# Keys and values of the recurrence turned by VectorE in squares of 32 and read back as rows

### What is the reference?

```python
q = jnp.einsum('bthd,hde->bthe', xh, w_q)
k = jnp.einsum('bthd,hde->bthe', xh, w_k) * (A_HDIM ** -0.5)
v = jnp.einsum('bthd,hde->bthe', uh, w_v)
...
def _mlstm_chunk_step(carry, inp):
    C, n, m = carry
    q, k, v, li, lf = inp
    ...
    sc = jnp.einsum('bhtd,bhsd->bhts', q, k) * jnp.exp(dmat - m_row[..., None])
    dec = jnp.exp(inter - m_row)
    num = jnp.einsum('bhts,bhsv->bhtv', sc, v) + dec[..., None] * jnp.einsum('bhvk,bhtk->bhtv', C, q)
    den = jnp.sum(sc, axis=-1) + dec * jnp.einsum('bhk,bhtk->bht', n, q)
    h = num / jnp.maximum(jnp.abs(den), jnp.exp(-m_row))[..., None]
    ...
    C_new = dc[..., None, None] * C + jnp.einsum('bhs,bhsv,bhsk->bhvk', ws, v, k)
    n_new = dc[..., None] * n + jnp.einsum('bhs,bhsk->bhk', ws, k)
    return (C_new, n_new, m_new), h
```

### What was edited?

VectorE turns each tile of k and v in squares of 32 x 32 in the first stage, 512 positions at a time, into four staging buffers. SyncE stores each in four transfers, regrouped so that the DRAM tensor `kvr_d` holds v and k of a position and head as one row. In the recurrence SyncE loads one block of 128 rows per chunk and head (256 KB) into one of eight buffers. The four transposes on TensorE and ScalarE's copy of the values go away; the scaled copy of the keys reads the loaded rows. Loads and stores of the sample states are put between the row loads, and some sums on GpSimd are moved to chunks 3 and 4.

```diff
@@ -108,6 +108,7 @@
         merge_d = dram("window_outputs", [T, 3, 520])
         rr_d = dram("mlstm_rows", [NCH, H, 2, CH])
         kv_d = dram("window_key_value_rows", [3, 2, T, 512])
+        kvr_d = dram("key_value_rows", [T, H, 2, 256])
 
         ident = CST[:, C_ID:C_ID + P]
         ones = CST[:, C_ONE:C_ONE + P]
@@ -534,6 +535,37 @@
                 src = a[("w_q_a", "w_k_a", "w_v_a")[x]][0, h].rearrange("(k p) n -> p k n", p=P)
                 sp.dma_start(qkv_at(h, x).rearrange("p (k n) -> p k n", k=2), src).then_inc(qkv_loaded(h, x)[0], 16)
 
+        SQUARES = [(x, h, e, half) for x, h in ((2, 0), (1, 0), (1, 1), (2, 1), (1, 2), (2, 2), (1, 3), (2, 3))
+                   for e in range(2) for half in range(2)]
+        STAGED = [XTRA[:, 1536 + 512 * n:2048 + 512 * n] for n in range(3)] + [TRIG[:, 1040:1552]]
+
+        def squares_of_burst(n):
+
+            return range(*((0, 4), (4, 8), (8, 16), (16, 32))[n])
+
+        def square_stored(n):
+
+            name = f"squares{n % 4}_stored"
+            earlier, final = (("memory_turned", 4), ("memory_copied", 4), ("constants_loaded", 32), ("inputs_loaded", INPUTS))[n % 4]
+            return sig_after(name, earlier, final).at(64 * (n // 4 + 1))
+
+        def turn_squares(dve, n):
+
+            x, h, e, half = SQUARES[n]
+            dve.wait_ge(*read_of(f"{'qkv'[x]}{h}_{e}"))
+            if n >= 4:
+                dve.wait_ge(*square_stored(n - 4))
+            src = big(6 * h + 2 * x + e, 512 * half, 512 * (half + 1)).rearrange("p (i s) -> p s i", s=16)
+            nc.vector.transpose(STAGED[n % 4].rearrange("p (s j) -> p s j", j=32), src).then_inc(sig("blocks_turned").up(), 1)
+
+        def store_squares(sp, n):
+
+            x, h, e, half = SQUARES[n]
+            sp.wait_ge(sig("blocks_turned").sem, n + 1)
+            rows = kvr_d[512 * half:512 * (half + 1), h, 2 - x].rearrange("(i s) (e a j) -> e a i s j", s=16, e=2, a=4)
+            for q in range(4):
+                sp.dma_start(rows[e, q], STAGED[n % 4][32 * q:32 * q + 32].rearrange("p (s j) -> p s j", j=32))                    .then_inc(square_stored(n)[0], 16)
+
         def stage1_sp(sp):
             load_item(sp, "u0"), load_item(sp, "u1")
             load_qkv(sp, 0, (2,))
@@ -542,10 +574,16 @@
             load_qkv(sp, 0, (0, 1))
             for h in (1, 2):
                 load_pair(sp, h)
+                for n in squares_of_burst(h - 1):
+                    store_squares(sp, n)
                 sp.wait_ge(job_done.sem, done("k0_1" if h == 1 else "v1_1"))
                 load_qkv(sp, h, range(3))
+            for n in squares_of_burst(2):
+                store_squares(sp, n)
             sp.wait_ge(job_done.sem, done("q2_0"))
             load_qkv(sp, 3, range(3))
+            for n in squares_of_burst(3):
+                store_squares(sp, n)
 
             sp.dma_start(o["conv_s"][0, :, 0:2, :], a["state_conv"][0, :, 1:3, :]).then_inc(s_out.sem, 16)
 
@@ -727,8 +765,11 @@
                 if j < 2:
                     dve.wait_ge(*read_of(f"u{j}"))
                 elif j % 2 == 0:
+                    turns = list(squares_of_burst(j // 2 - 1))
                     for x in range(14 * (j // 2 - 1), 14 * (j // 2)):
                         product_sum_dve(dve, x)
+                        if turns and (len(turns) > 4 or x % 14 >= 3):
+                            turn_squares(dve, turns.pop(0))
                     complete(dve, j - 1)
                 ub = ub_of(j)
                 if j == 0:
@@ -755,6 +796,8 @@
             def row(i, lo=0, hi=W):
                 return WK[0:H, i * WT + lo:i * WT + hi]
 
+            for n in squares_of_burst(3):
+                turn_squares(dve, n)
 
             dve.wait_ge(*read_of("gates"))
             dve.wait_ge(sig("gate_act").sem, 3)
@@ -783,6 +826,8 @@
                                         ALU.add).then_inc(step.up(), 1)
                 dve.wait_ge(step.sem, step.n)
             m = row(5, 0, T).rearrange("h (c t) -> h c t", c=NCH)
+            for n in range(len(SQUARES) - 4, len(SQUARES)):
+                dve.wait_ge(*square_stored(n))
             nc.vector.tensor_scalar(RR[:, :, 0, :], m, -1.0, None, ALU.mult).then_inc(sig("gate_rows_ready").up(), 1)
             dve.wait_ge(sig("gate_rows_ready").sem, sig("gate_rows_ready").n)
             mp = MPV[:, 0:NCH].unsqueeze(2).to_broadcast([H, NCH, CH])
@@ -796,7 +841,17 @@
         CV = 260
         CT = WK[:, 0:2 * H * CV].rearrange("p (h k n) -> p h k n", h=H, k=2)
         BS = WK[:, 2080:5152].rearrange("p (b h x t) -> p b h x t", b=3, h=H, x=2)
-        VA = WK[:, 5152:5672].rearrange("p (b n) -> p b n", b=2)
+        def key_value_buffer(n):
+
+            at = (4 if n % 8 < 4 else 22) * W + 514 * (n % 4)
+            return BIG[:, at:at + 514]
+
+        def VA(n):
+            return key_value_buffer(n)[:, 0:257]
+
+        def KR(n):
+            return key_value_buffer(n)[:, 257:513]
+
         KW = WK[:, 5672:6184].rearrange("p (b n) -> p b n", b=2)
         DD = WK[:, 6184:6440].rearrange("p (b n) -> p b n", b=2)
         SCT = WK[:, 6440:6696].rearrange("p (b n) -> p b n", b=2)
@@ -813,6 +868,21 @@
         def turn_bank(w):
 
             return (w + 1) % 2 if w < NU - 1 else 5
+
+        def rows_loaded(n):
+
+            return sig_after(f"key_value_rows{n % 4}_loaded", f"xc{n % 4}_saved", 32).at(16 * (n // 4 + 1))
+
+        def load_key_value_rows(sp, n):
+
+            c, h = n // H, n % H
+            if n < 4:
+                sp.wait_ge(sig(f"xc{n}_saved").sem, 32)
+            else:
+                sp.wait_ge(*rows_loaded(n - 4))
+            if n >= 8:
+                sp.wait_ge(sig("update_done").sem, n - 7)
+            sp.dma_start(key_value_buffer(n).rearrange("p (x d) -> p x d", x=2)[:, :, 0:256], kvr_d[c * P:(c + 1) * P, h])                .then_inc(rows_loaded(n)[0], 16)
 
         def stage2_sp(sp):
             sp.wait_ge(sig("gate_rows_ready").sem, 2)
@@ -827,28 +897,37 @@
             sp.wait_ge(sig("conv_saved").sem, 48)
             sp.dma_start(BS[:, 0, :, 1, :], rr_d[0, :, 1, :].partition_broadcast(P))\
                 .then_inc(sig("rows0_broadcast").sem, 16)
+            sp.wait_ge(sig("sample_cols").sem, 2)
+            for n in range(len(SQUARES) - 4, len(SQUARES)):
+                sp.wait_ge(*square_stored(n))
+            for n in range(4):
+                load_key_value_rows(sp, n)
             sp.wait_ge(sig("rows_exp").sem, 2)
-            for c in range(NCH):
+
+            def broadcast_rows(c):
                 if c >= 3:
                     sp.wait_ge(sig("ct_done").sem, H * (c - 2))
-                if c >= 1:
-                    sp.dma_start(BS[:, c % 3].rearrange("p h x t -> p (h x t)"),
-                                 rr_d[c].rearrange("h x t -> (h x t)").partition_broadcast(P))\
-                        .then_inc(sig(f"rows{c % 3}_broadcast").sem, 16)
-                if c == 2:
+                sp.dma_start(BS[:, c % 3].rearrange("p h x t -> p (h x t)"),
+                             rr_d[c].rearrange("h x t -> (h x t)").partition_broadcast(P))\
+                    .then_inc(sig(f"rows{c % 3}_broadcast").sem, 16)
+
+            for n in range(H, NU):
+                if n % H == 0:
+                    broadcast_rows(n // H)
+                if n == 2 * H:
                     load_pair(sp, PF)
-                if c == 3:
+                if n == 19:
                     pair_scalars_sp(sp)
-                if c == 5:
                     sp.wait_ge(sig("states_saved").sem, 128)
                     for i in range(3):
                         pair_load(sp, i)
-                if c == 6:
-                    pair_store(sp, 0)
-                    for i in (1, 2):
-                        pair_store(sp, i)
+                load_key_value_rows(sp, n)
+                i = (n - 25) // 2
+                if n >= 25 and n % 2 == 1:
+                    pair_store(sp, i)
+                    if i >= 1:
                         pair_load(sp, i + 2)
-            for i in range(3, EARLY_STATES):
+            for i in range(4, EARLY_STATES):
                 pair_store(sp, i)
                 if i == EARLY_STATES - 1:
                     load_pair(sp, PF + 1)
@@ -879,6 +958,10 @@
                     for gi in range(2):
                         h_sum(pool, "A", gi, T1)
                     sum_pair(pool, PF)
+                if c == 3:
+                    h_sum(pool, "A", 0, T2), h_sum(pool, "A", 0, T3)
+                if c == 4:
+                    h_sum(pool, "A", 0, T4), h_sum(pool, "A", 1, T2)
                 if c == 5:
                     pair_pool(pool, 0), pair_pool(pool, 1)
                 if c == 6:
@@ -886,11 +969,7 @@
                         pair_pool(pool, i)
             for i in range(5, EARLY_STATES):
                 pair_pool(pool, i)
-            pool.wait_ge(sig("kv_turned").sem, NU - 2)
-            h_sum(pool, "A", 0, T2), h_sum(pool, "A", 0, T3)
```

(41 more changed lines are left out.)

### What did one profiled run look like?

One profiled execution on the slowest core, in us unless ns is written; L12 is line 12 of the kernel. 1 busy time (PEld: TensorE's weight loads), 2 busy tenths in 40 slices (PEclk: granted clock), 3 DMA queues, 4 the chain that ended last, 5 costly groups with the idle time before them and its releaser, 6 DMA issues.

```text
span 1721.4 us, 22718 instructions
## 1 busy us (share of the span) xinstructions
PE 1706.3 (99%) x8250; PEld 1310.3 (76%) x8250; DVE 931.7 (54%) x1886; ACT 597.5 (35%) x1473; POOL 516.4 (30%) x551
## 2 busy tenths in 40 slices
PE   9999999999999999999999999999999999999998
PEld 5577765888888888844458888888888888889643
DVE  0444423676766656563653653366436744566775
ACT  1421234565555333352331223331333134533312
POOL 0161100325222002142003552146413643222640
PEclk9999999999999999999999999999999999999999
DMA  8411111246656334450121241236224673845323
GB/s 276 140 62 68 68 45 34 70 149 162 204 176 193 100 92 135 129 220 37 62 109 46 63 132 55 93 94 170 88 83 119 175 214 111 294 153 163 125 111 111
DMA packets 230253, 212.23 MB, mean 123 GB/s; under 512 B 97023, under 2 KB 187167, under 8 KB 229750
## 3 DMA queue, kind: packets, MB, share of 16 engines
q1 hardware_dynamic: 143736, 180.87, 32.8%
q10 hardware_dynamic: 86406, 29.91, 6.8%
HBM read 170.07 MB, written 47.55 MB: 126 GB/s over the span
## 4 chain that ended last, share of the span: by engine, by line
PE 93%; DVE 3%; POOL 1%; issue 1%; ACT 1%; ACTq 0%; DVEq 0%; POOLq 0%
PE PS L3783 51%; PE PS L2601 13%; PE PS L587 4%; PE PS L2137 3%; PE PS L308 3%; PE PS L413 3%; PE PS L2175 2%; PE PS L2148 2%; PE PS L2172 2%; PE PS L952 2%; PE PS L945 1%; PE PS L911 1%; PE PS L942 1%; PE PS L599 1%; DVE WK L747 1%
## 5 line engine op out<-in xcount | busy, mean ns | idle before, releaser
L3783 PE MATMUL PS<-HT,RING 128*128 128x258 f32 (+2 forms) x1776 | 443.7, 382 | 1.5 <-issue 1.2
L3783 PEld LDWEIGHTS PS<-HT,RING 128*128 128x128 f32 x1776 | 329.4, 190 | 50.1 <-issue 5.7
L3861 ACT ACTIVATE BIG<-PS 128x256 f32<-128x256 f32 (+2 forms) x140 | 53.9, 385 | 408.5 <-PE PS L3783 404.3
L3783 PE MATMUL PS<-BIG,RING 128*128 128x258 f32 (+1 forms) x656 | 159.1, 381 | 0.0
L3783 PEld LDWEIGHTS PS<-BIG,RING 128*128 128x128 f32 x656 | 123.3, 190 | 18.1 <-issue 0.2
L3783 PE MATMUL PS<-BIG,WK 128*128 128x258 f32 (+1 forms) x448 | 113.5, 384 | 1.1 <-DVE BIG L3248 1.1
L3783 PE MATMUL PS<-HT,CST 128*128 128x256 f32 (+2 forms) x432 | 110.0, 382 | 0.1
L2601 PE MATMUL PS<-BIG 128*128 128x512 f32 x232 | 106.6, 597 | 0.5 <-DVE BIG L3966 0.5
L3783 PEld LDWEIGHTS PS<-BIG,WK 128*128 128x128 f32 x448 | 82.6, 190 | 16.0 <-issue 4.5
L3783 PEld LDWEIGHTS PS<-HT,CST 128*128 128x128 f32 x432 | 79.7, 190 | 11.8 <-DVE BIG L3960 1.2
L587 PE MATMUL PS<-WK,RING 128*128 128x344 f32 x288 | 84.3, 453 | 0.0
(11 more groups left out here) (500 smaller groups left out, 3228.9 us busy)
## 6 DMA issues: line engine op xcount, KB each, us to landing
RING<-in_w_in_a SPq DMA_DIRECT2D x14, 1024.0 KB, 6.1
WK<-in_cache_mem_kv SPq DMA_DIRECT2D x56, 256.0 KB, 5.7
RING<-in_w_kv_b SPq DMA_DIRECT2D x12, 1024.0 KB, 5.4
RING<-in_w_in_b SPq DMA_DIRECT2D x12, 1024.0 KB, 5.5
WK<-in_cache_win SPq DMA_DIRECT2D x40, 256.0 KB, 5.5
window_key_value_rows<-WK ACTq DMA_DIRECT2D x148, 64.0 KB, 2.2
RING<-in_w_mkv SPq DMA_DIRECT2D x16, 512.0 KB, 4.9
BIG<-in_x_prompt SPq DMA_DIRECT2D x16, 512.0 KB, 3.1
```

What stands on the lines that cost most here:

```text
L3783: last = nc.tensor.matmul(PS[:, bank, 0:mid - lo], weight_block(u // 2, s, k), h_block(layer_of(u), u % 2, t, k), start=(k == 0 and j not ...
L3861: nc.scalar.activation(part(u, n2 if j == 0 else n1, lo, mid), PS[:, banks(u)[0], 0:mid - lo], ACT.Copy).then_inc(sig("projections_copied" ...
```

### How long did it take before?

| | |
|---|---|
| median of 3 runs | 1723.83 us (1723.46 to 1724.93) |
| the profiled execution | 1723.23 us, span 1721.4 us |
| PE busy | 1706.3 us, 99% |
| DVE busy | 931.7 us, 54% |
| ACT busy | 597.5 us, 35% |
| POOL busy | 516.4 us, 30% |
| chain that ended last | PE 93%, DVE 3%, POOL 1%, issue 1%, ACT 1% |
| the recurrence in the trace | about 304.9 to 408.0 us |

### What was expected?

The prediction took TensorE to set the time where the change acts. Its terms, 14 - 0.5 - 0.5 - 2.5 - 1 = 9.5 us, taken from 1723.8 us gave 1714.3 us, between 1709.5 and 1719.5.

### Did it help?

The edit cost 1.3% of the run time.

| | before | after |
|---|---|---|
| median | 1724.38 us (1723.46 to 1725.81, 4 runs) | 1746.89 us (1745.21 to 1748.69, 4 runs) |
| ratio | | 1.013, 95% interval 1.0112 to 1.0148 |
| span of the profiled execution | 1721.4 us | 1743.4 us |
| PE busy | 1706.3 us | 1701.0 us |
| start of the recurrence (first scores) | 304.85 us | 317.45 us |

The kernel is slower by 22.5 us. The stretch from the start to the first scores lost 12.6 us, and the recurrence, which was to become some 10.5 us shorter, is 9.0 us longer. The two make 21.6 us of the 22.0 by which the span grew.

A forecast was written before the change was run, and what follows sets the result against it.

The forecast's parts named there:

- the work removed: Recurrence: four transposes leave TensorE in all 32 units, 0.44 us each, 14 us in all, all on the path.
- the turn on VectorE: First stage: a turn of this shape takes VectorE about 1.10 us, 32 of them 35 us.
- The 0.5 us set aside for the first row load: Loading of the first rows from DRAM: allowed to cost 0.5 us.
- the 0.5 us allowed for the stores ahead of the weight loads: SyncE stores the last squares before loading the next projections' weights: allowed to cost 0.5 us.
- VectorE's 53 us of idle time: Before 283.98 us: VectorE's idle time, said to take in the sixteen turns in front of the gates.
- the strongest way to slower: SyncE's 128 stores: at 3 us of queue per square TensorE waits every burst, time near 1729 us; slower had 0.04.
- slower was given a chance of 0.04: Whole kernel: chance 0.04 of being slower by over 0.2%, against 0.91 for faster by over 0.2%.
- what comes back: Recurrence: part of the 14 us is lost again because VectorE is the next engine, 2.5 us plus 1 us.
- 2.5 for the 16 units beside the sample states: Recurrence beside the sample states: VectorE has little idle time left, so 2.5 us are taken off the gain.
- 1 for the first four: First four units of the recurrence: their period is short already, so 1 us is taken off the gain.
- 2.83 was forecast: Ordinary unit of the recurrence: a period of 2.83 us fits VectorE's idle time, instead of 3.27 us.
- 5.9 were forecast: Two units beside the sample states: VectorE needs some 5.9 us against TensorE's 5.66, with waits of 0.2 us between.

### Why was the prediction wrong?

The prediction was 1714.3 us (1709.5 to 1719.5), faster by 9.5 us; measured were 1746.89 us, slower by 22.5.

**The main cause.** The change puts transfers into the one queue of SyncE, which issues in order, and with the new order other transfers that TensorE needed stood behind. In the first stage the stores of the turned squares came ahead of the next projections' weights: these were issued at 278.5 instead of 261.4, and TensorE waited 10.7 us. With these two loads alone moved ahead of the last five squares the kernel took 1733.32 us, 13.6 us less. In the recurrence the gate rows of chunk 5 were issued behind the transfers of the sample scalars and states; with that one broadcast alone moved ahead it took 1739.08 us, 7.8 us less. And GpSimd's sums, moved or made late, met VectorE's scalars (small operations on 32 x 1 elements); with the sums and two broadcasts put back it took 1742.39 us, 4.5 us less, a step that the intervals of the times barely separate. All three edits together took 1723.40 us, ratio 0.9989 to before (0.9979 to 0.9999): they account for the loss.

**Right: the work removed.** The four transposes were taken at 0.44 us per unit, 14 us in all. That was right as work of TensorE: what is left in a unit comes to 2.83 us, where the period was 3.27. So was the turn on VectorE: 1.10 us was taken, 1.05 us measured. The 0.5 us set aside for the first row load were not needed; TensorE's waits have none for it.

**Wrong: the 0.5 us allowed for the stores ahead of the weight loads.** SyncE stores the last squares before it loads the weights, and the sum gave this 0.5 us. It was 10.7 us of waiting and 1.8 us of a slower clock. VectorE's 53 us of idle time was checked, and SyncE's was not. A store of this shape takes 0.63 us to issue, the last burst has 64 of them, and 64 x 0.63 = 40 us is already more than the 39.5 us from its first store at 232.5 to the first use of the weights at 272; with the gaps between them it was 45 us, and the weights then took 4.2 us to land. Counting transfers times issue time, from the stores of the same shape that the second layer makes on ScalarE's queue, would have shown it: the trace of before has a median of 0.64 us for those. The Trainium skill, page "DMA: Bandwidth & Descriptors", section "Issuing engines are not separate DMA queues", says that issuing from several engines only saves the sequencer's time, "which is usually small relative to the DMA itself". Here it was 0.63 us against a landing time of about 2.3 us, and over 64 transfers it was what ended last.

**Half right: the strongest way to slower.** The prediction named these stores: at 3 us of the queue per square, TensorE would wait at every burst and the time be near 1729 us, some 15 us over the forecast. A square cost 2.68 us; TensorE waited once, and the stores cost 13.6 us. But slower was given a chance of 0.04, and the rest of the loss was not in it.

**Left out: the order on SyncE and GpSimd in the recurrence.** The sum treated the moved lines of the diff as neutral. They cost 7.8 and 4.5 us. The diff shows both. The sample transfers stand ahead of the row broadcast of chunk 5. The broadcasts of chunks 1 and 2 stand behind row loads, so that GpSimd's first sums ran at 328 to 340 instead of 308 to 320, over VectorE's first group of scalars at 333 to 337. And of the four sums that go into chunks 3 and 4, the last two ran at 349.7 to 355.3, over its second group at 350.6.

**Mis-sized: what comes back.** 3.5 us were taken off for VectorE as the next engine: 2.5 for the 16 units beside the sample states and 1 for the first four. With all three places mended the recurrence still took 103.4 us, as long as before (103.2), so all 14 us came back. Three parts show in the trace of that kernel, some 14.5 us together.

- The turn of h takes 0.34 us instead of 0.22 in nearly every unit, since it now waits for ScalarE: 32 x 0.12 = 3.8 us, and a period of 2.95 us where 2.83 was forecast. The sum had no such term.
- The first group of VectorE's scalars was still slowed by GpSimd, with PE busy 1.66 of 5 us and a clock of 0.66 after it. The two units there took 5.0 us over the usual period. With the scalars two units later they met no sums, and the kernel took 1720.35 us, ratio 0.9975 (0.9962 to 0.9988), 2.4 us less by the ratios.
- Beside the sample states the two units at the first sample product took 1.3 us over the usual period and the twelve after them 4.4 us over; two of those twelve took 6.6 us on average where 5.9 were forecast. VectorE is busy for about 5.4 us of two such units before, so the 5.9 already left it some waits, but not enough.

What sets the last pace stays open. With the loads of the sample states issued earlier the median did not move (1723.77 us), though twelve units took 37.6 us instead of 39.9 in the profiled execution. The waits there go from TensorE through VectorE and ScalarE and back, and VectorE's work was not reduced in any run. How much the turn of h would give if it did not wait was not measured either.

### What carries over to other kernels?

Moving work from a full engine to transfers moves it into an issuing queue as well: count transfers times issue time for that queue, and list what stands behind them in its order, before looking at the bytes. When a diff reorders loads or sums on engines that seem idle, follow each moved line to what now waits for it; one broadcast behind a group of transfers cost more than half of what 128 transposes gave. And when an engine is relieved in a loop whose other engines run close behind, the new period is that of the next chain of waits through several engines, which has to be added up as a whole: 2.95 us here, and 3.3 beside the sample states, where TensorE's work is 2.83.

### What did the runs show of the hardware?

In these two transfers the time to issue went by their shape and not by their bytes. From the changed kernel's trace (engine op: duration ns min/median/max, first and last start us):

```profile
L567 SPq DMA_DIRECT2D key_value_rows<-XTRA x96: 549/628/1773, 136.3 to 274.2; - x96
...
L885 SPq DMA_DIRECT2D BIG<-key_value_rows x32: 359/360/970, 313.8 to 403.2; - x32
```

64 KB in pieces of 128 bytes took 0.63 us to issue, 256 KB in rows of 1 KB 0.36 us. While the row loads kept the share of the DMA engines at 0.99 to 1.06 (317 to 330 us), TensorE was busy for all of the 13 us, so the loads by themselves did not hold it.

VectorE's operations on 32 x 1 with two inputs in SBUF took 0.15 us beside an idle GpSimd and mostly 0.45 to 0.97 us beside a busy one. With one input the time did not grow: in the changed kernel a reciprocal of 128 x 1 took its usual 0.16 us at 338.83, in the middle of a GpSimd instruction that ran from 338.13 to 339.18. The Trainium skill, page "SBUF — State Buffer", section "SBUF: two separate sides", says that VectorE, with two SBUF inputs, and GpSimd take turns at a shared pair of ports, each for a whole instruction. By that rule an operation of 0.15 us waits for the rest of a sum of 0.6 to 1.0 us, and the trace agrees.

In the changed kernel a wait of 10.7 us left TensorE at a granted clock of 0.59 for the next 4 us, and one of 4.0 us left it at 0.66 for 5 us. The matmuls behind them in the chain took 1.8 us and 1.6 us more than at full clock (for the second, 1.22 us for the numerator's part from the state, 1.71 for the state update and 0.85 for the scores, which take 0.87, 0.87 and 0.44).
